# Attention with three score buffers, single banks for value sums and projections, masks multiplied into the probabilities, and a reordered load of the first weights

### What does this kernel compute?

```python
def token_mixer(xn, ...):
    proj = xn @ w_in                      # 2720 columns; xn = rmsnorm(x)
    ...                                   # retention from the first 2048 columns
    qh = rmsnorm(cq) @ w_uq               # 8 heads, 64 plain + 32 rotary columns
    kvh = rmsnorm(ckv) @ w_ukv            # 8 heads, 64 key + 64 value columns
    s = q @ k.T / sqrt(96)                # causal: s = -1e30 where key > query
    pr = softmax(s)
    mla_out = pr @ v
    return concat([ret_out, mla_out]) @ w_o
```

### Which lines change?

1. **Score buffers.** Three (`pairs[t % 3]`, banks 0 to 5) in place of two, and four buffers `PTS` in place of three. One bank (6) holds the value sums of every run, and one bank (7) takes every projection after the first five.
2. **Order.** TensorE's loop is scores(t+3), values(t-1), projections; values(t-1) also waits for its mask on the diagonal, and the first values of a run wait for the division of the run before.
3. **Masks.** The 512 mask matmuls go. VectorE multiplies the first 128 queries of each key block of a diagonal step by 0 or 1 (`mask`), 128 instructions in all. The mask is loaded at the end of stage 1, and the subtraction L1094 goes.
4. **Projections** are handed out whole: one every second or third step, none at the diagonal or just ahead of it unless it is urgent, at most two in a step.
5. **Head of stage 1.** Six staging buffers; the norm comes from the host as 128 x 8; `XT[1]` is loaded after the third odd piece is scaled; rows 2 and 3 of `x` are loaded ahead of the last two pieces; ScalarE makes the tables first and does the squares between the pieces; TensorE starts `project(0)` with the pieces that are there, four outputs at a time.
6. Values are stored with a stride of 82 in place of 96.

```diff
-    stg0 = [ckv_f32[:, i * INC:(i + 1) * INC] for i in range(3)]
+    NST0 = 6
+    stg0 = [ckv_f32[:, i * INC:(i + 1) * INC] for i in range(3)] + [t.bitcast(F32)[:, 0:INC] for t in (cqnT, KT_A, retT)]
...
     def sp_stage1(e):
...
-        e.dma_start(out=pmn, in_=pre_mix_norm.rearrange("(k p) -> p k", p=128), allow_slow_non_contiguous=True).then_inc(d_misc, 16)
+        e.dma_start(out=pmn, in_=pre_mix_norm).then_inc(d_misc, 16)
...
         for k in range(8):
-            if k >= 3:
-                j = k - 3
+            if k >= NST0:
+                j = k - NST0
                 e.wait_ge(a_w if j % 2 == 0 else v_w, j // 2 + 1)
...
+            if k in (2, 5):
+                for n in (0, 1) if k == 2 else (2, 3):
+                    if n >= 2:
+                        e.wait_ge(a_sx, n - 1)
+                    e.dma_start(out=XS[n % 2], in_=x_all[n * 128:(n + 1) * 128, :]).then_inc(d_x[n % 2], 16)
...
-        e.wait_ge(a_w, 4)
-        e.wait_ge(v_w, 4)
+        e.wait_ge(d_xT[0], 16)
+        for kc in range(8):
+            e.wait_ge(a_w if kc % 2 == 0 else v_w, kc // 2 + 1)
+            for b, (c0, ncols) in enumerate(((512, 512), (1024, 512), (2432, 288), (0, 512))):
+                ins = e.matmul(banks[b][:, 0:ncols], lhsT=XT[0][:, kc, 0:128], rhs=w_in3[:, kc, c0:c0 + ncols], start=(kc == 0), stop=(kc == 7))
+                if kc == 7:
+                    ins.then_inc((p_rk, p_rv, p_ck, p_rq)[b], 1)
+        e.wait_ge(v_rk, 1)
+        proj(0, 1536, 512, banks[0]).then_inc(p_rg, 1)
+        e.wait_ge(v_ve, 1)
+        proj(0, 2048, 384, banks[1]).then_inc(p_cq, 1)
...
+        tables(0)
+        for k in range(0, 8, 2):
+            if k == 4:
+                squares(0)
+                squares(1)
+            e.wait_ge(d_w0[k % NST0], 16 * (k // NST0 + 1))
+            e.activation(out=w_in3[:, k, :], in_=stg0[k % NST0], func=AF.Copy, scale=pmn[:, k:k + 1]).then_inc(a_w, 1)
+        for n in range(2, 4):
             squares(n)
+        deviation(0)
...
         turns(0)
+        e.wait_ge(v_w, 3)
+        e.dma_start(out=XT[1], in_=x_turned[1]).then_inc(d_xT[1], 16)
         turns(1)
...
+        e.dma_start(out=am, in_=amask).then_inc(d_am, 16)
         gated(NCH - 1)
...
+        if kind == "q":
+            return first_step(h, 2 * i) - 3
+        t = first_step(2 * h, i // 2) + i
+        return t - 3 if kind == "k" else t + 1
...
+            busy = t < NT and (diagonal(t) or (t + 1 < NT and diagonal(t + 1)))
+            pace = 2 if it[0] == "o" or need < t + 14 or it[1] in (3, 6, 7) else 3
+            if need <= t + 2 or t >= NT or (since >= pace and not busy):
+                waiting.remove(able[0])
+                items_at[t].append(len(items))
+                items.append(it)
+                since = 0
...
-        return banks[w] if w < 4 else banks[6 + w % 2]
+        return banks[w] if w < PRO else banks[7]
...
+        def item(w):
+            kind, h, i = items[w]
+            if w > PRO:
+                made(count[w - 1])
...
         def scores(t):
...
+            if t >= 3:
+                e.wait_ge(a_exp, t - 2)
+            ps = pairs[t % 3]
...
-                if kc >= 2 * g:
-                    ins = e.matmul(ps[:, c0:c0 + 128], lhsT=ident, rhs=am3[:, blk - 8 * g, :], start=False, stop=True)
...
         def values(t):
...
-            if kc == 0 and r >= 2:
-                e.wait_ge(v_on, r - 1)
+            if kc == 0 and r >= 1:
+                e.wait_ge(v_on, r)
...
+            if diagonal(t):
+                e.wait_ge(v_mk, 2 * r + kc - 2 * g + 1)
...
+        scores(2)
+        for t in range(NT + 4):
+            if t + 3 < NT:
+                scores(t + 3)
+            if 1 <= t <= NT:
+                values(t - 1)
+            for w in items_at[t]:
+                item(w)
...
         for t in range(NT):
+            if t >= 4:
+                e.wait_ge(p_pv, t - 3)
             e.wait_ge(p_sc, t + 1)
...
+            e.activation(out=PTS[t % 4][:, 0:n], in_=pairs[t % 3][:, 0:n], func=AF.Exp).then_inc(a_exp, 1)
...
+        def mask(t):
+            h, g, kc = steps[t]
+            e.wait_ge(a_exp, t + 1)
+            n = width(t)
+            p3 = PTS[t % 4][:, 0:4 * n].rearrange("p (j q) -> p j q", j=4)[:, :, 0:128]
+            e.tensor_tensor(out=p3, in0=p3, in1=am3[:, 4 * (kc - 2 * g):4 * (kc - 2 * g) + 4, :], op=ALU.mult).then_inc(v_mk, 1)
...
+        for t in range(NT + 4):
+            if t < NT and diagonal(t):
+                mask(t)
+            if 1 <= t <= NT and last(t - 1):
+                normalise(t - 1)
+            for w in items_at[t]:
                 item(w)
```

More of the change, by code:

```diff
@@ L211, in build_program @@
     d_misc, d_pos = sem("d_misc"), sem("d_pos")
-    d_w0 = [sem("d_w0_%d" % i) for i in range(3)]
+    d_w0 = [sem("d_w0_%d" % i) for i in range(NST0)]
     d_xT = [sem("d_xT%d" % i) for i in range(2)]
@@ L451, in deviation @@
             e.activation(out=xsd[:, 4 * c:4 * c + 4], in_=xv[:, 4 * c:4 * c + 4], func=AF.Sqrt).then_inc(a_sd, 1)
-        for n in range(2):
+        tables(0)
[6 more added lines that the diff above has]
+        for n in range(2, 4):
             squares(n)
[L455 to L458, removed]
+        deviation(0)
+        for n in range(4, 6):
             squares(n)
-        tables(0)
-        deviation(0)
         for n in range(NB):
@@ L675, in pool_stage1 @@
         cg.e = e
-        for c in range(2):
-            e.dma_start(out=XT[c], in_=x_turned[c]).then_inc(d_xT[c], 16)
+        e.dma_start(out=XT[0], in_=x_turned[0]).then_inc(d_xT[0], 16)
         cg.mark(e.memset(ones_t, 1.0))
@@ L880, in build_program @@
[L880 to L900, removed]
-                waiting.remove(o)
-                items.append(o[2])
-                half_done = [o, 0]
-            o, u = half_done
-            if u > 0 and spare <= 0 and o[0] > t + 4 and t < NT - 1:
-                break
-            units_at[t].append((len(items) - 1, u))
-            spare -= COST[o[2][0]]
-            half_done = [o, u + 1] if u + 1 < UNITS[o[2][0]] else None
@@ L910, in build_program @@
-    assert not waiting and half_done is None
+            t = first_step(2 * hp + 1, g + 1) + 2
+            order.append((t + 24, t, ("o", hp, g)))
+    order.sort(key=lambda o: (o[0], o[1]))
+    items = [("q", 0, 0), ("k", 0, 0), ("v", 0, 0), ("k", 0, 1), ("v", 0, 1)]
+    PRO = len(items)
+    waiting = [o for o in order if o[2] not in items]
+    items_at = [[] for _ in range(NT + 4)]
+    since = 9
+    for t in range(NT + 4):
+        since += 1
+        for _ in range(2):
+            able = [o for o in waiting if o[1] <= t]
+            if not able:
+                break
+            need, start, it = able[0]
+            busy = t < NT and (diagonal(t) or (t + 1 < NT and diagonal(t + 1)))
[5 more added lines that the diff above has]
+                since = 0
+            else:
+                break
@@ L1036, in pe_stage2 @@
         scores(1)
-        for t in range(NT):
-            if t + 2 < NT:
-                scores(t + 2)
-            values(t)
-            for w, u in units_at[t]:
-                unit(w, u)
+        scores(2)
[5 more added lines that the diff above has]
+            for w in items_at[t]:
+                item(w)
     def act_stage2(e):
```

114 lines of the change are left out of this document (47 added, 67 removed).

### What did one profiled run look like?

The page is one execution under the profiler, slowest core; times in us unless marked ns, Lnnn a source line. Parts: engine busy times, 40 slices in busy tenths (PEclk is TensorE's granted clock), DMA queues, the critical chain, the costliest instruction groups (busy, mean ns, idle before and its releaser), DMA issues. The chain is left out here.

```text
span 1805.4 us, 38784 instructions; the slowest of 8 cores (1794.9 to 1805.4 us)
## 1 busy us (share of the span) xinstructions
PE 1578.6 (87%) x13833; PEld 968.8 (54%) x13984; DVE 703.0 (39%) x1616; ACT 1032.9 (57%) x1547; POOL 461.1 (26%) x517
## 2 busy tenths in 40 slices
PE   0499999999976999989989888887999999999998
PEld 0255555555544777777777777443444444444433
DVE  0266776767754434324314310253122121221233
ACT  2456566565634999989999899683122131221243
POOL 2266666766550000000000040242010020110144
PEclk9899999999987999999999999998999999999999
DMA  8544434344332000000000394599340130220762
GB/s 230 167 112 116 117 107 112 112 118 109 80 26 53 2 2 2 2 2 3 2 2 2 49 157 87 158 301 189 63 135 35 30 140 0 65 105 1 187 233 117
DMA packets 55096, 159.29 MB, mean 88 GB/s; under 512 B 15360, under 2 KB 17408, under 8 KB 51712
## 3 DMA queue, kind: packets, MB, share of 16 engines
q1 hardware_dynamic: 35360, 115.58, 19.5%
q0 software_dynamic: 19552, 41.23, 14.3%
HBM read 162.37 MB, written 33.55 MB: 109 GB/s over the span
## 5 line engine op out<-in xcount | busy, mean ns | idle before, releaser
L1057 ACT ACTIVATE arena<-ps 128x1024 bf16<-128x1024 f32 x576 | 528.4, 973 | 63.4 <-PE ps L1008 32.7
L268 PE MATMUL ps<-arena 128*128 128x512 bf16 (+2 forms) x1873 | 367.5, 352 | 84.0 <-DVE arena L600 61.5
L1008 PE MATMUL ps<-arena 128*128 128x256 bf16 (+1 forms) x2304 | 354.1, 266 | 64.0 <-ACT arena L1057 46.1
L268 PEld LDWEIGHTS ps<-arena 128*128 128x128 bf16 x1920 | 183.7, 97 | 254.9 <-issue 88.1
L1008 PEld LDWEIGHTS ps<-arena 128*128 128x128 bf16 x2304 | 195.8, 96 | 132.0 <-issue 98.9
L1025 PE MATMUL ps<-arena 128*128 128x65 bf16 x4352 | 225.4, 193 | 2.2 <-issue 1.7
L1025 PEld LDWEIGHTS ps<-arena 128*128 128x128 bf16 x4352 | 203.3, 97 | 14.8 <-issue 3.0
L1456 ACT ACTIVATE arena<-ps 128x512 f32<-128x512 f32 x88 | 52.7, 598 | 240.9 <-PE ps L1385 240.8
L1383 PE MATMUL ps<-arena 128*128 128x512 bf16 x704 | 168.3, 380 | 3.2 <-DVE arena L1526 1.7
L1385 PE MATMUL ps<-arena 128*128 128x512 bf16 x704 | 167.2, 378 | 0.0
L1405 PE MATMUL ps<-arena 128*128 128x512 bf16 x688 | 153.0, 378 | 6.9 <-DVE arena L1506 6.3
(11 more groups left out here) (204 smaller groups left out, 2074.6 us busy)
## 6 DMA issues: line engine op xcount, KB each, us to landing
arena<-x_all SPq DMA_DIRECT2D x80, 512.0 KB, 3.5
arena<-x_turned POOLq DMA_DIRECT2D x16, 1024.0 KB, 8.0
hs<-arena SPq DMA_DIRECT2D x28, 512.0 KB, 3.1
arena<-hs SPq DMA_DIRECT2D x28, 512.0 KB, 6.5
arena<-w_in SPq DMA_DIRECT2D x8, 1360.0 KB, 12.2
out<-arena SPq DMA_DIRECT2D x16, 512.0 KB, 2.6
end<-arena SPq DMA_DIRECT2D x12, 512.0 KB, 3.5
arena<-end SPq DMA_DIRECT2D x12, 512.0 KB, 14.4
```

The source lines that it names most:

```text
L268: ins = e.matmul(bank[:, 0:ncols], lhsT=xt[:, kc, t], rhs=w_in3[:, kc, c0:c0 + ncols], start=(kc == 0), stop=(kc == 7))
L1008: ins = e.matmul(ps[:, c0:c0 + n], lhsT=KTS[h % 3][:, blk * 128:(blk + 1) * 128], rhs=QT3[:, h % 2, q], start=True, stop=(kc < 2 * g))
L1057: e.activation(out=PTS[t % 3][:, 0:n], in_=pairs[t % 2][:, 0:n], func=AF.Exp).then_inc(a_exp, 1)
```

### How long did it take before?

| | us |
|---|---|
| runs of the kernel (median of 3) | 1810.22 (1808.1 to 1828.51) |
| the profiled execution | 1807.24 |
| its span, first to last instruction, core 2 | 1805.4 |
| first matmul of stage 1 / of stage 2 | 61.5 / 544.5 |
| first and last `exp` of attention start | 560.4 / 1141.2 |
| first matmul of stage 3 / of the SwiGLU network | 1144.7 / 1230.9 |
| busy over the span: TensorE, ScalarE, VectorE, GpSimd | 1578.6, 1032.9, 703.0, 461.1 |

### Did it help?

The kernel now needs 4.0% less time.

The changed kernel takes 1741.34 us (median, 1739.18 to 1742.30) where the kernel before takes 1809.16: 0.9601 of it, 95% interval 0.9534 to 0.9668. Forecast were 1722, between 1702 and 1760. The profiled execution took 1742.30 us, its slowest core 1740.5; before, 1807.24 and 1805.4.

| from, to | before | after | gained | forecast | gained, mean of the eight cores |
|---|---|---|---|---|---|
| start to VectorE's first product | 75.41 | 63.73 | 11.7 | 14 | 13.4 |
| last product of stage 1 to first exp | 38.9 | 30.8 | 8.1 | 8.8 | 7.4 |
| first exp to end of the last | 581.4 | 533.1 | 48.3 | 62.4 | 48.8 |
| all else | 1109.7 | 1112.9 | -3.2 | 0 | -2.0 |

What follows compares the result with a forecast made beforehand. Attention was taken as bound by ScalarE's exps, held back by the loop through two score buffers. From 1807.24, less 62.4 us in attention, 8.8 at the boundary and 14 at the head, came 1722, range 1702 to 1760.

Steps and rivals of the forecast that it cites:

- the rival with ScalarE at 0.955: Attention: each wide exp still takes 0.955 us, 18 us more over 512, whole 1740; chance 0.17.
- Loop of two buffers: Attention: exp and scores through two buffers take 1.92 us per two steps where ScalarE needs 1.84; three buffers unbind it.
- ScalarE's cadence: Attention: wide exps follow each other every 0.92 us, narrow ones 0.49, so a head needs 62.8 us.
- Heads 1 to 7: Attention: 64.0 us each, 1.2 over ScalarE's need for hand-offs, bounds 62.8 and 68; 448 us for seven.
- ScalarE is the bound in heads 1 to 7: Attention: TensorE needs 48 to 60 us a head there, below ScalarE's 62.8.
- Head 0: First attention head: set by TensorE and VectorE, waits for the projections' bank some 0.5 us each; 71 us, bounds 66 and 81.
- Masks: Attention diagonals: 512 matmuls, 28 us, leave TensorE; VectorE's 128 multiplications take 0.6 us each, hidden.
- One bank for sums: Attention run ends: values wait some 0.8 us for the division, hidden, or 0 to 0.4 us at 64 places.
- the rival of the run ends: Attention: late divisions run the buffers dry; 1.33 us per end eats the gain, 1.9 gives 1843; chance 0.04.
- Single banks hold TensorE back: Attention rival, with VectorE: heads at 67.5 us, head 0 at 76, attention 548.5, whole 1751; chance 0.18.
- Boundary: Stage 1 to attention: TensorE's 9.82 us mask wait goes, VectorE's later mask costs 1; 8.8 us less.
- Head: Start of stage 1: last piece lands at 57, 4.3 us follow, first product at 61.3 instead of 75.4; 14 us less.

Runs made afterwards that it cites:

- By halves: Key and value projections of blocks 2 to 7 of the first pair of heads cut in two, against the changed kernel: 1737.09 us.
- all together: Changed kernel plus late tile, late mask wait, five probability buffers, first loop projection in sums' bank, blocks 2 to 5 halved, second pair's projections faster: 1721.76 us.

### Why the prediction held, and where it missed

The time alone decides little: 1741 lies beside the rival with ScalarE at 0.955 (1740), and the other parts have to be told apart by the traces.

**Loop of two buffers: right**, shown by putting it back (42.6 us, where attention gained 48.8 on the mean), though not alone: without the step of delay 32.2 are lost as well. **ScalarE's cadence**: 0.92 taken, 0.90 measured, so the rival at 0.955 falls. From figures of the Trainium skill (ScalarE: Activation LUTs, What ACT_TABLE_LOAD costs) the prediction works out an estimate of 0.946 us; the trace disagrees, 0.904 or 0.905 in 358 of 512 places.

**Heads 1 to 7**: 448 forecast, 453 measured. By 0.90 and 0.48 they would be 430, so 23 us were lost where I gave 1.2 a head; that 448 came so near is luck, a faster cadence against larger waits. One step that I left out is the four probability buffers: I said that ScalarE has two exps in hand and didn't look at what an exp waits for besides its scores. The fifth gives 7 of the 23 back (62.2, 66.0, 62.2, 64.6, 63.4, 64.8, 62.9 are 446), 2.2 of them in head 6.

The other step is "ScalarE is the bound in heads 1 to 7". The sign named for it, TensorE waiting for ScalarE at most scores, is missing: such waits are 4.9 us at 20 places, and scores start within 0.2 us of the end of the exp that frees their buffer at 231 of 573 places, 61 of 72 in head 7 but 15 in head 2. In head 2 TensorE's need was put at 60.3 us; it is busy 62.8 of 66.9 and waits 0.5 for ScalarE. So part of the 16 us that stay lies with TensorE and VectorE's copies; how much, no run tells.

**Head 0: missed.** "I take 71" measured 79.8, 8.8 of the 14.1 us that attention lacks. The cause was named (one bank, two copies of 0.69), and the price of a wait, some 0.5 us, was near (10.2 us in 18 places on core 1). The step that failed is that these waits were added to a need of TensorE spread over the whole head, 63.3 us: they fall, with the projections, into the first 24 steps, which take 33.0 us at the full clock, with TensorE busy 24.0, where ScalarE needs 20. By halves head 0 is 71.7, so the copies cost 6.1, and TensorE's clock, granted at 0.57 and 0.75 in two stretches of 5 us, 2.0 on this core.

**Masks**: 0.6 taken, 0.423 measured, hidden as forecast; the matmuls removed were worth 7.9 us net. **One bank for sums**: TensorE waits 3.9 us for the division, under the 0.4 at 64 places of the bound; the rival of the run ends, with 1.33 us each, falls: against 0.92 and 0.49 a step 12.3 us are lost there in all, 0.19 each. **Single banks hold TensorE back** was right for head 0, near in length for head 2 (66.9 for 67.5), and wrong for most others; no run gives the projections their second bank back throughout, nor the old planner or the old stride of values.

**Boundary**: 8.1 for 8.8. The mask landing later was priced at 1, bound 2; moving the wait gives 1.9, the bound nearly.

**Head**: 11.7 for 14, 13.4 on the mean. Order and chain are right, 4.3 us behind the last piece; the term mis-sized is its landing, 59.4 instead of 57. The tile's share of that was right, 6 forecast and 6.2 measured when it goes; so the piece alone was set too early, 52.5 on the mean instead of 51. The Trainium skill (DMA: Bandwidth & Descriptors, Queues, rings and completion order) has each engine take packets in turn from queues with work; the trace fits that, 36.3% of the engines' time for the tile beside 55.0% for SyncE's queue, and packets of both start in each microsecond from 49 to 56. But the tile wasn't through before the last piece: they landed at 59.52 and 59.32. Which part of the new order at the head gave what, the buffers or ScalarE's list, no run parts.

**What comes after** was 3.2 us worse (2.0 on the mean), where I took nothing: 2.0 of it from the first output projection to the gate's, with TensorE's clock at 0.79 from 1074 to 1090, where the kernel before has 0.91 from 1142 to 1160. No run tells why.

### What carries over to other kernels?

When a loop through buffers is opened, count every buffer that the bound engine's next instruction waits for: here the third score buffer gave a third of the gain without values a step behind, and a fourth stage, the probabilities, was among the next to bind. Ask head by head which engine has time to spare: where projections stood, TensorE had none. A mean over equal-looking heads hides the one at the start, where projections stand closest; cost its first steps by themselves, with the copies that free the bank. A transfer moved away from the start lands beside another: let it wait for the last thing that is needed sooner.

### What was unexpected of the hardware?

A large load can hold TensorE up though no operand comes by it. In the kernel with all together, on core 0, in head 6, with the 2.10 MB of the output weights on 48.8% of the DMA engines' time from 920 to 950 us, TensorE's timeline has:

```profile
937.83 0.26 PE L1058 MATMUL ps<-arena 128*128 128x65 bf16 x3
940.42 0.20 PE L1058 MATMUL ps<-arena 128*128 128x65 bf16 x1 [2.33 <-issue]
...
941.00 0.97 PE L1012 MATMUL ps<-arena 128*128 128x512 bf16 x2
941.77 1.06 PE L1039 MATMUL ps<-arena 128*128 128x256 bf16 x4
```

It waits for nothing that the profile shows, and its granted clock from 940.4 to 945.0 is 0.63, between the two levels of 1.2 and 2.4 GHz: scores take 1.06 instead of 0.60. The trace has packets of a queue marked instruction, 16 KB each, 6 to 9 us apart in the 38 us ahead of the load; across the load 16.1 us pass, and TensorE goes on 2.3 us after the packet of 938.12 starts. The eight cores agree: gaps of 11.7 and 13.7 us go with no wait, 14.6 to 15.7 with 0.4 to 1.5, 16.1 and 16.2 with 2.3 and 2.1, and on all six cores that wait TensorE goes on 2.2 to 2.4 us after the packet. That the load delays the fetch of TensorE's instructions is therefore the likely reading, though the packets don't name their engine.

With the load in eight pieces the longest gaps are 9.7 to 12.8 us, and head 6 takes 64.7 on every core instead of 64.7 to 68.0. But pace isn't all: with five buffers and with values ahead of scores the load comes in two pieces too, and no core waits so for over 0.25 us while it runs, at gaps of 9.7 to 12.5 us; and the pieces left the waits of head 7 where the next weights load.
